# Modulation pieces of two channel tiles and two blocks in the gate loop, one selection for two blocks, loops over two steps

## The edit

A piece of the modulation's weights in the gate loop is still 1 MB in one of the two buffers, but holds two channel tiles of each of two blocks, and two transfers of half a megabyte fill it. Eight pieces make a set of two blocks: four are multiplied in the even step and four in the odd step, all into the same bank. The 32-row groups 0 and 1 of the bank hold the first block, 2 and 3 the second. One copy to `part`, one selection of four matmuls with an 18-column matrix `sel2`, and one bias addition then close both blocks, in the odd step. The loops of all engines run over two steps, and TensorE has its first two steps ahead of the loop where it had one. The number of modulation matmuls stays.

```diff
+SET_CHUNKS = 8
+SETS = KT // 2
...
-            def ada_load(ot, j):
-                sp.wait_ge(ada_used, ot * 4 + (32 + j - 1))
-                sp.dma_start(adaw[j % 2][:], ada_src(ds(ot + ADA1_BLOCKS, 1), j))\
-                    .then_inc(ada_loaded[j % 2], 16)
+            def ada_load(i, a):
+                sp.wait_ge(ada_used, i * SET_CHUNKS + (ADA1_USED + a - 1))
+                j, h = a // 2, a % 2
+                for b in range(2):
+                    src = w_ada[ds(i * 2 + (ADA1_BLOCKS + b), 1), j:j + 1, :, 2 * h:2 * h + 2, :]
+                    sp.dma_start(adaw[a % 2][:, 2 * b:2 * b + 2, :], src.rearrange("a b p k n -> p (a b k) n"))\
+                        .then_inc(ada_loaded[a % 2], 16)
...
+            def first_of_set(i):
+                ada_loads(i, 2)
+                gate_loads(i * 2)
+                ada_loads(i, 4)
+                br_load(i * 2 + 1)
+                ada_loads(i, 6)
+
+            with sp.Fori(0, SETS - 1) as i:
+                first_of_set(i)
+                gate_loads(i * 2 + 1)
+                ada_loads(i + 1, 0)
+                br_load(i * 2 + 2)
+            first_of_set(SETS - 1)
...
+                half_ = sel2[:, NSEQ * (q // 2):NSEQ * (q // 2) + NSEQ]
+                chain.link(select(half_, [[-1, NSEQ]], -32 * q, 1, ALU.not_equal, 1.0))
...
-                save_part(ot + ADA1_BLOCKS)
+                if odd:
+                    save_part(i + ADA1_BLOCKS, i * SET_CHUNKS + (ADA1_USED + SET_CHUNKS))
...
+            def save_mods(n, chunk):
+
+                dve.wait_ge(ada_sel, n + 1 + 1)
+                bias = par[:, ds(chunk, 8)].rearrange("p (b c) -> p b c", b=2).unsqueeze(3).broadcast_to([P, 2, 4, NSEQ])
+                tt(mod[:, ds(chunk, 8), :].rearrange("p (b c) s -> p b c s", b=2),
+                   bank[7][:, 0:8 * NSEQ].rearrange("p (c b s) -> p b c s", b=2, s=NSEQ), bias, ALU.add).then_inc(mod_ready, 1)
...
-                save_mod(ot + ADA1_BLOCKS, ot * 4 + 2 * KT)
+                if odd:
+                    save_mods(i + ADA1_BLOCKS, i * 8 + 2 * KT)
...
-            def ada_select(n):
+            def ada_set(i, a):
+
+                pe.wait_ge(ada_loaded[a % 2], i * 128 + 32 * (a // 2 + 1))
+                for k in range(4):
+                    last = mm(bank[6][32 * k:32 * k + 32, :], cT[:, 2 * a + k % 2, :], adaw[a % 2][:, k, :], start=a == 0,
+                              stop=a == SET_CHUNKS - 1, tile_position=(0, 32 * k))
+                last.then_inc(ada_used, 1)
+
+            def ada_select(n, by):
 
                 pe.wait_ge(part_ready, n + 1 + 1)
                 pe.wait_ge(mod_ready, n + 1)
+                w = by.shape[1]
                 for c in range(4):
-                    last = mm(bank[7][:, NSEQ * c:NSEQ * c + NSEQ], part[:, P * c:P * c + P], sel[:, 0:NSEQ], start=True, stop=True)
+                    last = mm(bank[7][:, w * c:w * c + w], part[:, P * c:P * c + P], by, start=True, stop=True)
                 last.then_inc(ada_sel, 1)
...
-                        pe.wait_ge(part_ready, ot + ADA1_BLOCKS + 1)
-                        for j in range(2):
-                            ada_chunk(adaw[j], j, ada_loaded[j], ot * 32 + 16)
-                for j in range(2, 4):
-                    ada_chunk(adaw[j % 2], j, ada_loaded[j % 2], ot * 32 + 32)
+                        if not odd:
+                            pe.wait_ge(part_ready, i + ADA1_BLOCKS + 1)
+                        for a in range(2):
+                            ada_set(i, 4 * odd + a)
+                for a in range(2, 4):
+                    ada_set(i, 4 * odd + a)
                 pe.wait_ge(merged_ready, ot + 1)
                 for n in range(3):
                     branch(ot, n)
-                    if n == 1:
-                        ada_select(ot + ADA1_BLOCKS)
+                    if n == 1 and odd:
+                        ada_select(i + ADA1_BLOCKS, sel2[:])
 
-            gates_step(0, 3)
-            with pe.Fori(1, KT) as ot:
-                gates_step(ot, 0)
+            gates_step(0, 3, 0, 0)
+            gates_step(1, 0, 0, 1)
+            with pe.Fori(1, SETS) as i:
+                gates_step(i * 2, 0, i, 0)
+                gates_step(i * 2 + 1, 0, i, 1)
```

More of the change, by code:

```diff
@@ L60 @@
 ADA_CHUNKS = 4
+SET_CHUNKS = 8
+SETS = KT // 2
+ADA1_USED = ADA1_BLOCKS * ADA_CHUNKS
 MIX_TILES = 48
@@ L180, in build @@
             ("wr", [P, KT, 32], F32), ("mod", [P, 6 * KT, NSEQ], F32), ("par", [P, N_PAR], F32), ("ident", [P, P], F32),
-            ("ones", [P, P], F32), ("tri", [P, P], F32), ("iota", [P, CAP], F32), ("sel", [P, NR + 1], F32),
+            ("ones", [P, P], F32), ("tri", [P, P], F32), ("iota", [P, CAP], F32), ("sel", [P, NR + 1], F32), ("sel2", [P, 2 * NSEQ], F32),
             ("w4", [P, 4], F32), ("br", [P, NR], F32), ("valid", [P, 3], F32), ("lg", [P, 3, NR], F32),
@@ L184, in build @@
             ("sc", [P, 3, 40], F32), ("rnd", [P, 8], I32), ("cbg", [P, 3, EPG], F32), ("wS", [P, 1], F32))
-        wr, mod, par, ident, ones, tri, iota, sel, w4, br, valid, lg, mk, cb, rk, sc, rnd, cbg, wS = region(
+        wr, mod, par, ident, ones, tri, iota, sel, sel2, w4, br, valid, lg, mk, cb, rk, sc, rnd, cbg, wS = region(
             o_p, o_end, *lasting)
@@ L372, in _, with gate_loads, ada_loads @@
             ada_load(0, 1)
-            with sp.Fori(0, KT - 1) as ot:
-                ada_load(ot, 2)
-                ada_load(ot, 3)
+            def gate_loads(ot):
                 for n in range(3):
                     gate_load(ot + 1, n, ot * GATE_HALVES + (MIX_HALVES + 2 * n + 2))
[L378 to L382, removed]
+            def ada_loads(i, a):
+                ada_load(i, a)
+                ada_load(i, a + 1)
+            def first_of_set(i):
[10 more added lines that the diff above has]
+            first_of_set(SETS - 1)
             def wo_load(v, s):
@@ L476, in _ @@
             gp.memset(sel[:], 0.0)
+            gp.memset(sel2[:], 0.0)
             gp.memset(tri[:], 1.0)
@@ L633, in root, with save_part @@
                 act.activation(v_rs[:], v_var[:], ACT.Sqrt).then_inc(std_ready, 1)
-            def save_part(n):
-                act.wait_ge(ada_used, n * 4 + 4)
+            def save_part(n, used):
+                act.wait_ge(ada_used, used)
                 act.wait_ge(ada_sel, n + 1)
@@ L652, in _ @@
             for q in range(4):
-                save_part(2 * q)
-                save_part(2 * q + 1)
+                for n in (2 * q, 2 * q + 1):
+                    save_part(n, ADA_CHUNKS * (n + 1))
                 modulate(xa, a1, SH1, q, q + 1)
@@ L700, in merged_heads, with gates_step @@
                 act.activation(mh[:, 4 * q:4 * q + 4, :], merged[:, 4 * q:4 * q + 4, :], ACT.Copy).then_inc(mh_ready, 1)
-            def gates_step(ot, unit):
+            def gates_step(ot, unit, i, odd):
                 for n in range(3):
@@ L711, in gates_step @@
                         merged_heads(q)
-                save_part(ot + ADA1_BLOCKS)
+                if odd:
+                    save_part(i + ADA1_BLOCKS, i * SET_CHUNKS + (ADA1_USED + SET_CHUNKS))
                 for k in (9, 10, 11):
                     split_hi(unit(ot, k))
-            with act.Fori(0, KT - 1) as ot:
-                gates_step(ot, gate_unit)
-            gates_step(KT - 1, gates_then_wo)
+            with act.Fori(0, SETS - 1) as i:
+                gates_step(i * 2, gate_unit, i, 0)
+                gates_step(i * 2 + 1, gate_unit, i, 1)
+            gates_step(KT - 2, gate_unit, SETS - 1, 0)
+            gates_step(KT - 1, gates_then_wo, SETS - 1, 1)
             merged_heads(3)
@@ L938, in gates_step @@
                 tt(dst, dst, gt[:, 0, :], ALU.add).then_inc(merged_ready, 1)
[L940 to L944, removed]
+            with dve.Fori(0, SETS - 1) as i:
+                chain.loop(i, 6)
+                gates_step(i * 2, gate_unit, i, 0)
+                gates_step(i * 2 + 1, gate_unit, i, 1)
+            chain.end(SETS - 1)
+            gates_step(KT - 2, gate_unit, SETS - 1, 0)
+            gates_step(KT - 1, gates_then_wo, SETS - 1, 1)
             merged_rests(3)
@@ L1233, in _ @@
                         ada_chunk(ring8[4 * b + j], j, slot_loaded[4 * b + j], it * 16 + 16)
-                    ada_select(n)
+                    ada_select(n, sel[:, 0:NSEQ])
             def half(unit, b, hi, lo, first, start, stop):
@@ L1315, in branch, with gates_step @@
                 half(gate_unit(ot, 6 + n), 3 + n, hi, lo, 0, True, True)
-            def gates_step(ot, begun):
+            def gates_step(ot, begun, i, odd):
                 for n in range(3):
@@ L1348, in shifts @@
                 last.then_inc(sh_done, 1)
-                pe.wait_ge(part_ready, ADA1_BLOCKS + KT + 1)
-                pe.wait_ge(mod_ready, ADA1_BLOCKS + KT + 1)
+                pe.wait_ge(part_ready, ADA1_BLOCKS + SETS + 1)
+                pe.wait_ge(mod_ready, ADA1_BLOCKS + SETS + 1)
                 for f in range(KT):
```

## The computation

```python
mod = (c @ w_ada + b_ada)[:, None, :]          # c: 1 prompt + 8 sample rows of 2048; w_ada: 2048 x 12288
sh1, sc1, gt1, sh2, sc2, gt2 = jnp.split(mod, 6, axis=-1)
h = rmsnorm(x, g_norm1) * (1 + sc1) + sh1      # 256 + 32 = 288 tokens, 2048 channels
proj = h @ w_in
...
branches = jnp.einsum('blnw,nwd->blnd', jnp.stack([y_a, y_b, y_c], axis=2), w_br)   # three of 1024 -> 2048
gate = jax.nn.sigmoid(gates.reshape(B, L, 3, D_MODEL))
merged = jnp.sum(gate * branches, axis=2)
x = x + gt1 * (merged @ w_o)
h2 = rmsnorm(x, g_norm2) * (1 + sc2) + sh2
x = x + gt2 * hier_moe(h2, ...)                # 16 experts, two of a group per token
```

## The kernel as it stood

| | |
|---|---|
| median of 3 runs | 1615.03 us (1611.13 to 1615.72) |
| the profiled execution | 1615.81 us, span 1614.0 us, mean granted clock 0.975 |
| TensorE busy | 1518.1 us, 94% of the span |
| chain that ended last | PE 81%, DMA 14%, DVE 2% |
| HBM read | 452.93 MB, 283 GB/s over the span |

### Its profile

How to read it: one execution, slowest core, us unless ns; L and a number is a source line. 1 busy time by engine, 2 the same in 40 slices (tenths; PEclk the granted TensorE clock), 3 DMA queues, 4 the chain that set the end, 5 groups by cost and what they waited for, 6 DMA issues and landing times.

```text
span 1614.0 us, 25973 instructions
## 1 busy us (share of the span) xinstructions
PE 1518.1 (94%) x10284; PEld 1181.9 (73%) x10284; DVE 572.3 (35%) x844; ACT 472.4 (29%) x586; POOL 230.5 (14%) x390
## 2 busy tenths in 40 slices
PE   6779999999999999999999999998999989989984
PEld 3259999999989989899899899996544434434432
DVE  2134444433543334433344335544132222222224
ACT  2223333334333443433434434432101101101102
POOL 0006677810510000000000001220000000000002
PEclk9779999999999999999999999999999999999997
DMA  9994455443167766567665677544999999999991
GB/s 379 422 394 169 163 169 180 159 166 122 43 274 279 292 265 270 221 273 291 266 275 221 270 292 305 204 161 159 359 422 421 422 420 422 422 421 422 422 417 64
DMA packets 63115, 456.67 MB, mean 283 GB/s; under 512 B 7728, under 2 KB 8112, under 8 KB 9440
## 3 DMA queue, kind: packets, MB, share of 16 engines
q1 hardware_dynamic: 62352, 454.66, 70.7%
q0 software_dynamic: 720, 1.41, 0.3%
HBM read 452.93 MB, written 3.12 MB: 283 GB/s over the span
## 4 chain that ended last, share of the span: by engine, by line
PE 81%; DMA 14%; DVE 2%; ACT 1%; issue 1%; SPq 1%; DVEq 0%; ACTq 0%
PE bank_g L1242 14%; PE bank_g L1244 14%; PE bank_g L1243 14%; PE bank_g L1517 9%; PE bank_y L1551 5%; DMA ring<-in_w_ada 5%; DMA dring<-in_w_down 5%; PE bank_y L1242 4%; PE bank_y L1243 4%; PE bank_y L1244 4%; DMA ring<-in_w_up 4%; PE bank_y L1213 4%; PE bank_g L1460 1%; PE bank_y L1222 1%; DVE x L1097 1%
## 5 line engine op out<-in xcount | busy, mean ns | idle before, releaser
L817 DVE TENSOR_TENSOR wl<-mixw,wh 128x1024 fp32r<-128x1024 f32 x224 | 285.0, 1275 | 445.0 <-ACT wh L629 438.5
L1242 PE MATMUL bank_g<-hh,wh 128*128 128x288 f32 x1280 | 383.0, 299 | 6.7 <-DVE wl L817 6.7
L1243 PE MATMUL bank_g<-hl,wh 128*128 128x288 f32 x1280 | 379.2, 296 | 0.0
L1244 PE MATMUL bank_g<-hh,wl 128*128 128x288 f32 x1280 | 377.8, 295 | 0.0
L629 ACT ACTIVATE wh<-mixw 128x1024 fp32r<-128x1024 f32 x224 | 236.4, 1058 | 302.7 <-PE bank_g L1244 188.7
L1242 PEld LDWEIGHTS bank_g<-hh,wh 128*128 128x128 f32 x1280 | 241.6, 189 | 20.4 <-issue 13.4
L1244 PEld LDWEIGHTS bank_g<-hh,wl 128*128 128x128 f32 x1280 | 242.6, 190 | 0.0
L1517 PE MATMUL bank_g<-ring,xg 128*64 128x512 f32 x1008 | 225.6, 595 | 18.1 <-DMA ring<-in_w_up 11.4
L1243 PEld LDWEIGHTS bank_g<-hl,wh 128*128 128x128 f32 x1280 | 241.9, 189 | 0.1
L1517 PEld LDWEIGHTS bank_g<-ring,xg 128*64 128x64 f32 x1008 | 77.2, 137 | 147.1 <-issue 145.7
L1551 PE MATMUL bank_y<-dring,hidT 128*64 128x512 f32 x512 | 112.3, 594 | 12.6 <-DVE x L817 9.3
(11 more groups left out here) (284 smaller groups left out, 2100.1 us busy)
## 6 DMA issues: line engine op xcount, KB each, us to landing
adaw<-in_w_ada SPq DMA_DIRECT2D x64, 1024.0 KB, 6.4
ring<-in_w_up SPq DMA_DIRECT2D x64, 1024.0 KB, 20.8
dring<-in_w_down SPq DMA_DIRECT2D x64, 1024.0 KB, 21.0
ring<-in_w_gate SPq DMA_DIRECT2D x62, 1024.0 KB, 19.3
mixw<-in_w_mix SPq DMA_DIRECT2D x48, 1024.0 KB, 4.9
mixw<-in_w_gt SPq DMA_DIRECT2D x48, 1024.0 KB, 8.5
ring<-in_w_ada SPq DMA_DIRECT2D x32, 1024.0 KB, 17.7
brw<-in_w_br SPq DMA_DIRECT2D x16, 1536.0 KB, 9.4
```

Of the source, the lines that this page charges most:

```text
L817: return dve.tensor_tensor(out, a, b, op)
L1242: mm(out, wh[:, s, k, :], hi[:, first + k, :], start=start and k == 0, stop=False)
L1243: mm(out, wh[:, s, k, :], lo[:, first + k, :], start=False, stop=False)
L1244: last = mm(out, wl[:, s, k, :], hi[:, first + k, :], start=False, stop=stop and k == HALF - 1)
```

## Forecast, written ahead of the run

TensorE was taken to bound the gate loop: eight selections fewer save 7.1 us, wider remaining ones cost at most 0.3 us, so 6.8 us less. Predicted 1608.2 us, range 1604.5 to 1611.8.

## Timing with the edit

Change in run time: -0.36%.

| | before | after |
|---|---|---|
| median | 1615.05 us (6 runs, 1611.13 to 1616.04) | 1607.38 us (6 runs, 1605.29 to 1609.3) |
| profiled execution | 1615.81 us, span 1614.0 us | 1605.29 us, span 1603.5 us |

The ratio of the times is 0.9964, with a 95% interval from 0.9951 to 0.9977: faster by 3.7 to 7.9 us.

The account below looks back on a forecast made before the run.

Parts of the forecast that it names:

- The bound: Gate loop: TensorE is busy for all of a 33.70 us step, so only what it is given to do counts.
- the eight selections that were left out: Gate loop, TensorE: 8 of 16 selections go, each costing 0.89 us, 7.1 us less in all.
- the place from which it counts: Without the selection, the L1243 matmul starts two 0.13 us pitches after 572.79 plus one for its L1242, about 573.05, not 573.94.
- the sum: Whole kernel: 7.1 us for eight selections, less at most 0.3 us for wider ones, gives 6.8 us less.
- the wider result: Remaining selections in the gate loop have 18 columns for 9, costing at most 0.3 us in all.
- the step on the transfers: Gate-loop loads: half transfers move the same bytes; a piece lands in 5.7 us, pairs are used some 15 us apart; no loss.
- The strongest way to a slower kernel: TensorE's doubled loop body refetched at 6 branches back, 5.7 us each: loses 34 us, about 1642 us; slower by over 0.3%: 0.07.
- what follows would move forward as a whole: Behind the gate loop: all is released by its end, expert loads too, so the DMA-full stretch moves forward without taking gain back.

## Review

### Why the prediction was right in sign, near in size by some luck, and wrong about the transfers

**The bound was right.** The forecast took TensorE's time in the gate loop as the only time that counts. In the kernel before and in the changed one it is busy for the whole of a pair of steps, 67.40 and 66.50 us, and one selection put in or left out moves the pair by 0.89 us.

**The main cause is the eight selections that were left out.** Each was priced at 0.89 us, by how much later the next weights' matmul starts, and not at the 0.80 us that the chain shows for it. (The prediction's words for the place from which it counts can be read as three starts of 0.13 us; its number has two, and the pairs of steps bear out the number.) With eight selections put back into the changed kernel a pair of steps went back from 66.50 to 67.40 us, and the kernel took 1614.85 us, against 1607.38 us for the changed kernel in an earlier set of runs. Two kernels with neither waits for pieces nor a fallen clock, timed in one set, show it best: the kernel before with its loops over two steps, which has 16 selections, took 1611.19 us, and the changed kernel with whole pieces in one transfer, which has 8, took 1604.33 us. The stretch around the loop went from 551.18 to 544.03 us between them: 7.15 us, where the sum had 7.1 before it took off 0.3 us for the wider result. That 0.3 us was an upper bound and did not appear: a pair of steps with two selections of 18 columns took 67.40 us, as one with two of 9 columns did.

**The step that failed is the one on the transfers**, that two half transfers move the same bytes and a piece lands long before it is used. That holds from the second step on, where no wait for a piece is seen. In the first step the loads are released only by the end of the token mixing, 6.5 us before the first piece is wanted, and landings there take longer than the median of 5.7 us that the prediction went by: 6.70 us for the last half of the second piece, 8.51 us for that of the fourth. TensorE waited 0.52 and 1.69 us, and the step lost 2.57 us. The bytes are indeed the same, but while the DMA engines were busy for 0.94 to 0.96 of the time they moved 315 GB/s with half transfers and 375 GB/s with whole ones. With the weights laid out so that one transfer fills a piece the waits went and the kernel took 1604.33 us; the stretch was 2.61 us shorter. Whether it is the number of transfers or their shorter rows is open. The sum should have been 7.1 less 2.6, that is 4.5 us, and with it about 1610.5 us. The trace of before had the hint: TensorE's weight loads waited for a piece twice, 1.1 us together, both in that first step.

**So the median came out nearer the forecast than the mechanism warrants.** The predicted gain of 6.8 us (to 1608.2 us) stands against 4.5 us that the traces give, and against 3.7 to 7.9 us by the ratio. The set of runs of the experiments has the changed kernel only with something altered, but gives an estimate: 1604.33 plus 2.61 us, or 1614.85 less 7.1 us, is 1606.9 to 1607.8 us, 3.9 to 4.8 us below the 1611.69 us of the kernel before. The difference of the medians, 7.67 us, holds more, since the executions of the kernel before differ among themselves: in its profiled one TensorE's clock was granted at 0.66 for 10.13 us ahead of the loop, where the same work otherwise takes 7.17 us. The kernel before with nothing changed but the length of its loops showed full clock there. Across the 25 executions taken with the experiments it ran from 1607.73 to 1617.1 us with a median of 1611.69. Six of them took over 1615 us, at a mean granted clock of 0.971 to 0.975, and the others had 0.974 to 0.979; of the six executions beside which the change was timed, four took over 1615 us. So the median of 1615.05 us had more of the long executions in it than the larger set would give, which is luck. The granted clock is lower in them; in which stretch it was low is known of single executions only.

**The strongest way to a slower kernel was rightly held unlikely.** It was that the doubled loop body of TensorE would be fetched again at each branch back. The kernel before with two-step loops alone took 1611.19 us, ratio 1.0 (0.9985 to 1.0015), at 67.40 us a pair, with 0.31 us of idle time of TensorE in the whole stretch. In the changed kernel the larger instruction queue moved 6 packets of 16 KB from 484 to 590 us, up to and around the body's first pass, and none from 590 to 940 us, through the passes that followed (a single packet of 8 KB came on the other one). So the doubled body wasn't fetched again. The Trainium skill, in "Runtime: NRT & Kernel Launch", section "Instruction fetch mechanics", gives TensorE room for 2048 instructions. The trace agrees: this body of about 507 matmul and 506 weight-load records ran from what had been fetched once.

**That what follows would move forward as a whole was right, within noise.** From the end of the gate loop to the end of the kernel it is 628.49 us before and 626.27 us after; 625.38 us in the kernel with the loops alone and 627.15 us in the one with whole pieces. These 3 us have no order by the change, so the transfer-bound experts neither ate the gain nor added to it.

### What to carry to other kernels

Where one engine is busy without a gap, a small operation on it is worth the distance by which it delays its neighbour's start, times its count; the copies and additions saved here on other engines were worth nothing. Read the margin of a load at the first use behind a wait and not in the steady loop: here it was near zero there, and half transfers cost 2.6 us of the 7.1 gained. And look at the granted clock of both profiles ahead of comparing spans, as one short fall in one of them was worth 2.96 us here, more than half of the effect.

### What was not expected of the hardware

- 32 matmul records of 18 columns, 3.48 us in a row with TensorE never idle, brought the clock down: granted 0.53 in the 3.58 us behind them, every second step. Eight such records (0.80 us) didn't. For 32 selections added 26 to 28.5 us were expected, and 38.8 were measured. "TensorE: Matmul & The Clock Gate" of the Trainium skill, section "The HAM clock gate", gives the clock two levels, 1.2 and 2.4 GHz. The trace agrees: matmuls of 288 columns start 0.24 or 0.13 us apart.
- The same fall comes or stays away from one execution to the next at the same place, behind 1.48 us of idle time and small matmuls of 128 and 32 columns: granted 0.66 for 10.13 us in the profile of before and in that with 32 selections added, and 1.00 over the same 49 records (7.17 us) in that of the changed kernel. The same page calls the count of matmuls at the low level, at the start of a kernel, variable between runs. Here the like is seen in the middle of one, between kernels that are the same at this place.
- Filling 1 MB with two transfers of 4 KB rows for one of 8 KB rows raised the DMA share of a pair of steps from 0.67 to 0.72 at the same 268 to 269 GB/s, at no cost to TensorE outside the first step. In the first step, with the DMA engines busy for 0.94 to 0.96 of the time, they moved 315 GB/s with it and 375 GB/s without.
